# A query head's sums of squares by transposes and ScalarE's accumulation, in a fused two-layer encoder trunk

## Chip, cores and metric

One Trainium2 chip, one of its cores. The metric is the device time of one launch in microseconds (us), lower is better. Engines: PE is TensorE's matrix unit and PEld its weight load, DVE is VectorE, ACT is ScalarE, POOL is GpSimd, SP is SyncE. "Bank" is one of the eight 128x512 fp32 banks of PSUM.

## What is computed

Two token batches (512 prompt and 256 sample tokens, width 1024, taken together as 768 tokens) pass through two layers with the same weights. Layer 0 mixes by gated linear attention and a Fourier transform, layer 1 by grouped-query softmax attention; each is followed by a SwiGLU network. The change touches the attention of layer 1 alone:

```
h = rms_norm(x, norm_g)
q, k, v = split(h @ w_in)          # 8 query heads, 2 key and 2 value heads, 128 wide
q = rope(rms_norm(q, qn_g))        # norm over the 128 features of each head and token
k = rope(rms_norm(k, kn_g))
pr = softmax(q @ k.T * 128**-0.5)  # prompt over 512, sample over 256 tokens
x = x + (pr @ v) @ w_out
```

## The kernel before

All is kept with features on the partitions and the 768 tokens along the free dimension. A product in fp32 accuracy is three products of high and low parts (L574 to L576, or the helper's callers). In the stage touched here the input projection runs as 15 units, one of 128 output features each: two key heads, two value heads, eight query heads, and the first three tiles of the output projection. A unit is 48 products of 384 columns (fewer in the last three), cut into eight slots, 0 to 3 for the first half of the tokens and 4 to 7 for the second. The list PLAN says what else each engine does in a slot; every engine walks the same slots in order, waits in order, and each goes at its own pace, held by semaphores.

A query head h whose unit is done goes on beside the next units. Let `at` be the first slot of the unit after its own:
- slot at: VectorE has scaled the unit out of PSUM into `T[2 + i % 2]` (`evacuate_half`, L1949, one half in slot 4 of the unit and one in slot 0 of the next); ScalarE squares it into `T[1]` (`head_evacuate`, L1400).
- at+2, "sums": TensorE sums the squares of each token over the features with six products of `T[1]` against a column of ones (`head_sums`, L1010, in bank 3 for a query head), ScalarE takes the root (`head_root`, L1409), VectorE the reciprocal (`head_inverse`, L1959), which is later the scale of the softmax.
- at+4, "turn": VectorE finishes the rotary embedding (`turned`, L1965 and L1968), with a copy of the head that SyncE's DMAs brought with its quarters exchanged, and GpSimd's cosine part (L2074).
- at+8, "split": ScalarE (L1421) and GpSimd (L2076) split it into high and low parts.
- at+11 to at+16: six steps of 128 queries (four of the prompt, two of the sample). Scores on TensorE in banks 0 and 1 by turns, row maximum (`largest`, L1980, L1983) on VectorE, exponential with the row sum (`exponentials`, L1428) on ScalarE. One slot later VectorE scales the row (`normalized`, L1989, L1991).
- at+14 to at+19, "flip": TensorE transposes the scaled rows (`flip`, L1033), ScalarE copies them out (L1437). After them come the products with the values (L1043, in slots at+19 and at+21), ScalarE's copy (L1443) and VectorE's low part (L1997).

As a unit lasts eight slots, the scores of one head (slots 3 to 7 and 0 of a unit) and the sums and turn of the next head (slots 2 and 4 of the same unit) stand side by side. Within one slot VectorE takes the maximum and the softmax of the earlier head ahead of what belongs to the later head. ScalarE and VectorE also split the next unit's weights (`ahead`, L1128, L1492, after slot 2's other work in a query unit). The scores of step j wait until the exponential of step j-2 is done; a flip waits for the scaled row.

Of the kernel before, what the change touches and what calls it, by code (L numbers as in the profile page):

```python
# [24 lines left out]
ACT = mybir.ActivationFunctionType  # L25
# [4 lines left out]
P = 128  # L30
D = 1024
KT = D // P
SEQ, DEC = 512, 256
TOK = SEQ + DEC
TT = TOK // P
# [7 lines left out]
AH, KVH, HD = 8, 2, 128  # L43
# [21 lines left out]
QK = [(n, kind, j) for n, (kind, j, _) in enumerate(C_UNITS) if kind in "qk"]  # L65
# [13 lines left out]
BASE, _n = {}, 0  # L79
# [63 lines left out]
CHAIN = {"ab": 0, "o": 1, "ffn0": 1 + HEADS, "c": 2 + HEADS, "qk": 3 + HEADS, "ffn1": 3 + HEADS + len(QK)}  # L143
# [59 lines left out]
def _put(slot, *event):  # L203
    PLAN.setdefault(slot, []).append(event)


UNIT_OF = [n for n, _, _ in QK]
# [15 lines left out]
for _i, (_n, _kind, _j) in enumerate(QK):  # L223
    _at = 8 * (_n + 1)
    if _kind == "q":
        for _r in range(HEAD_STEPS):
            _put(_at + 11 + _r, "scores", _j * HEAD_STEPS + _r)
        for _r in range(HEAD_STEPS):
            _put(_at + 12 + _r, "softmax", _j * HEAD_STEPS + _r)
    _put(_at + 2, "sums", _i)  # L230
    if _kind == "k":
        _put(_at + 5, "broadcast", _i)
    _put(_at + (6 if _kind == "k" else 4), "turn", _i)
    _put(_at + 8, "split", _i)
SLOTS = max(max(PLAN), 8 * len(C_UNITS) + 2) + 1
# [14 lines left out]
def reads(n):  # L250

    return sum(COUNTED[:n + 1])


def trunk_kernel(nc, x_prompt, x_sample, ab_w_in, ab_w_out, c_w_in, c_w_out, w_gate, w_up, w_down,
                 columns, up_pad, tables, rope, dft, y_prompt, y_sample):
    ctx = ExitStack()
    with ctx:
        place = [-(-nc.sbuf_base // 32) * 32]

        def at(name, shape, offset, dt=F32):
            return nc.alloc_sbuf_tensor_at(name, [P, *shape], dt, offset=offset)

        def fresh(nbytes):
            place[0] += -(-nbytes // 32) * 32
            return place[0] - -(-nbytes // 32) * 32
# [26 lines left out]
        middle = at("middle", [FG, 2, 2], fresh(FG * 4 * 4))  # L293
        negmax = at("negmax", [2, 2], fresh(32))
        expsum = at("expsum", [2, 2], fresh(32))
        assert place[0] <= nc.sbuf_usable_end, (place[0], nc.sbuf_usable_end)
        ident, mask = tab[:, 0, :], tab[:, 1:3, :]

# [90 lines left out]
        def sem(name):  # L389
            return ctx.enter_context(nc.semaphore(name))  # L390
# [36 lines left out]
        wave_done, wave_hi, wave_lo = sem("wave_done"), sem("wave_hi"), sem("wave_lo")  # L427
        y_done = sem("y_done")
        silu_done, prod_done, act_hi, act_lo = sem("silu_done"), sem("prod_done"), sem("act_hi"), sem("act_lo")
        qk_sq, turn_landed, turn_scaled, rope_gained = sem("qk_sq"), sem("turn_landed"), sem("turn_scaled"), sem("rope_gained")  # L430
        qk_cos, qk_sum, qk_hi, qk_lo = sem("qk_cos"), sem("qk_sum"), sem("qk_hi"), sem("qk_lo")
        s_done, s_max, s_neg, s_exp, s_inv, s_norm = (sem("s_done"), sem("s_max"), sem("s_neg"), sem("s_exp"),
# [138 lines left out]
        def _(pe):  # L571
# [432 lines left out]

            def head_sums(i):
                pe.wait_ge(qk_sq, i + 1)
                bank = 3 if QK[i][1] == "q" else 0
                pe.wait_ge(root_done, CHAIN["qk"] + i)
                for m in range(TT):
                    last = pe.matmul(misc_ps[:, bank, 2 * m:2 * m + 2], T[1][:, m * P:(m + 1) * P], ones[:, :],  # L1010
                                     start=True, stop=True)
                last.then_inc(colsum_done, 1)

            def attention_scores(j):
                _, h, s0, ln, qt = STEPS[j]
# [31 lines left out]
            def between(slot):  # L1047
                for what, i in PLAN.get(slot, ()):
                    if what == "sums":
                        head_sums(i)  # L1050
                    elif what == "broadcast":
                        broadcast(CHAIN["qk"] + i)
                    elif what == "scores":
                        attention_scores(i)
                    elif what == "flip":
                        flip(i)
                    elif what == "values":
                        values(i)
                    elif what == "values_turn":
                        pe.wait_ge(unit_read, reads(BASE["c"] + slot // 8 - 1))  # L1060
                        if i:
                            pe.wait_ge(vT_read, HEADS + i)
                        for m in range(TT):
                            last = pe.transpose(unit_ps[:, 1, m // HT, (m % HT) * P:(m % HT + 1) * P],
                                                v_flat[i][:, m * P:(m + 1) * P], ident)
                        last.then_inc(vT_done, 1)
# [41 lines left out]
        def _(act):  # L1108
# [293 lines left out]
            def head_root(i):  # L1402

                g = CHAIN["qk"] + i
                act.wait_ge(colsum_done, g + 1)
                act.wait_ge(inv_done, g - 1)
                if QK[i][1] == "q":

                    act.activation(root[:, g % 2, :], misc_ps[:, 3, 0:2 * TT:2], ACT.Sqrt,  # L1409
                                   bias=cols[:, COL["eps_sum"]:COL["eps_sum"] + 1]).then_inc(root_done, 1)  # L1410
                else:
                    act.activation(root[:, g % 2, :], misc_ps[:, 0, 0:2 * TT:2], ACT.Sqrt, scale=1.0 / HD,
                                   bias=cols[:, COL["eps"]:COL["eps"] + 1]).then_inc(root_done, 1)

            def head_hi(i):
                if QK[i][1] == "k":
# [37 lines left out]
            for slot in range(SLOTS):  # L1454
                j = slot // 8 - 1
                if slot == 8 * (UNIT_OF[KVH] + 1) - 4:
                    gained_ropes("q", 2)
                for what, i in PLAN.get(slot, ()):
                    if what == "flip":
                        flipped(i)  # L1460
                if slot % 8 == 0 and j in UNIT_OF:
                    act.wait_ge(unit_read, reads(BASE["c"] + j))
                    head_evacuate(UNIT_OF.index(j), BASE["c"] + j)
                for what, i in PLAN.get(slot, ()):
                    if what == "sums":
                        head_root(i)
                    elif what == "split":
                        head_hi(i)
                    elif what == "scores":
                        exponentials(i)  # L1470
                    elif what == "values":
                        result_hi(i)
                    elif what == "values_turn":
                        values_turned(HEADS + i + 1, unit_ps[:, 1, :, 0:HALF], v_c[:, :, i * HD:(i + 1) * HD])
                if slot - PREP_SLOT.get(slot // 8 - 1, 0) in range(8, 8 * len(C_UNITS) + 1, 8):
                    ahead(BASE["c"] + j)
# [6 lines left out]
        def _(dve):  # L1483
# [450 lines left out]
            def evacuate_half(j, half):  # L1934
                n, (kind, k, _) = BASE["c"] + j, C_UNITS[j]
                ps = unit_ps[:, 0, half, 0:HALF]
                dve.wait_ge(unit_done if half else half_done, n + 1 if half else j + 1)
                if kind == "v":
                    done = dve.tensor_tensor(v_flat[k][:, half * HALF:(half + 1) * HALF], ps, rstd[:, half, :], ALU.mult)
                elif kind == "o":  # L1940
                    done = dve.tensor_tensor(x[:, k, half * HALF:(half + 1) * HALF], ps,
                                             x[:, k, half * HALF:(half + 1) * HALF], ALU.add)
                else:
                    i = UNIT_OF.index(j)
                    if i >= 2:
                        dve.wait_ge(qk_sq, i - 1)
                        dve.wait_ge(qk_cos, i - 1)
                        dve.wait_ge(turn_landed, 4 * 16 * (i - 1))
                    done = dve.tensor_tensor(T[2 + i % 2][:, half * HALF:(half + 1) * HALF], ps, rstd[:, half, :], ALU.mult)  # L1949
                done.then_inc(unit_read if half else half_read, 1)  # L1950
# [50 lines left out]
            for slot in range(SLOTS):  # L2001
                j = slot // 8
                if slot % 8 == 0 and 0 < j <= len(C_UNITS):
                    evacuate_half(j - 1, 1)
                elif slot % 8 == 4 and j < len(C_UNITS):
                    evacuate_half(j, 0)
                for what, i in PLAN.get(slot, ()):
                    if what == "sums":
                        head_inverse(i)
                    elif what == "turn":  # L2010
                        turned(i)
                    elif what == "scores":
                        largest(i)
                    elif what == "softmax":
                        normalized(i)
                    elif what == "result":
                        result_lo(i)
                if slot - PREP_SLOT.get(slot // 8 - 1, 0) in range(8, 8 * len(C_UNITS) + 1, 8):
                    ahead(BASE["c"] + j - 1)
# [140 lines left out]
```

## Time and profile before

| | us |
|---|---|
| median of 3 runs | 1642.14 (1639.72 to 1643.8) |
| the profiled execution's own time | 1640.27 |
| its span on the core | 1638.4 |
| PE busy / DVE / ACT / POOL | 1601.1 / 1046.5 / 662.5 / 81.1 |
| the six products of a head's sums, L1010 | 14.0 us busy in 120 records |

The span is the time from the first to the last instruction of the profiled execution; its own time adds what lies around it. An engine's busy time is the time in which at least one of its instructions ran. TensorE's records overlap, so the start of one to the start of the next says what it costs.

### The profile page before, as it was taken

The numbers are of one execution on the slowest core, as the hardware profiler recorded it, in microseconds if no ns is written. First come the engines' busy times: TensorE is split into PE (matmuls) and PEld (weight loads), VectorE is DVE, ScalarE is ACT, GpSimd is POOL, SyncE is SP. The second block draws the span as 40 slices with busy tenths as digits, with TensorE's granted clock in tenths as the row PEclk, the third lists the DMA queues.
The fourth block names the chain that finished last, engine by engine and source line by source line (L and its number), as shares of the span: only waits on it lengthen the run. The fifth ranks groups of instructions, "written<-read, shape, count | busy, mean of one in ns | idle before, by whom it ended". The sixth has DMA issues, their size and how long they took to land.

```text
span 1638.4 us, 23808 instructions
## 1 busy us (share of the span) xinstructions
PE 1601.1 (98%) x9444; PEld 1552.1 (95%) x9444; DVE 1046.5 (64%) x1620; ACT 662.5 (40%) x1068; POOL 81.1 (5%) x50
## 2 busy tenths in 40 slices
PE   6999899999999999999999999999999999999998
PEld 5999889989999999999999888798999999999998
DVE  5433665776776577477654666678767747756764
ACT  4532224553343244144332666555424414423431
POOL 3000100000000000000122122000000000000000
PEclk9999999999999999999999999999999999999999
DMA  4121002121222122212222211031222221221222
GB/s 139 52 65 53 26 27 65 53 77 52 78 78 78 52 78 79 77 52 71 80 70 79 66 44 39 12 91 52 65 80 63 84 71 52 71 84 52 78 77 78
DMA packets 197294, 108.12 MB, mean 66 GB/s; under 512 B 5536, under 2 KB 195104, under 8 KB 197184
## 3 DMA queue, kind: packets, MB, share of 16 engines
q1 hardware_dynamic: 195520, 104.61, 22.7%
q8 instruction: 76, 1.25, 0.3%
q0 software_dynamic: 288, 1.57, 0.3%
q10 hardware_dynamic: 1376, 0.42, 0.1%
q14 instruction: 34, 0.28, 0.1%
HBM read 99.51 MB, written 3.15 MB: 63 GB/s over the span
## 4 chain that ended last, share of the span: by engine, by line
PE 92%; DVE 4%; ACT 1%; issue 1%; DMA 1%; ACTq 0%; DVEq 0%
PE unit_ps L574 15%; PE unit_ps L576 14%; PE unit_ps L575 14%; PE unit_ps L876 13%; PE unit_ps L878 13%; PE unit_ps L877 13%; PE unit_ps L1043 2%; PE misc_ps L1010 1%; PE misc_ps L574 1%; PE misc_ps L576 1%; PE misc_ps L575 1%; PE unit_ps L769 1%; DMA w_raw<-in_ab_w_in 1%; DVE w_lo L1492 1%; DVE negmax L1980 1%
## 5 line engine op out<-in xcount | busy, mean ns | idle before, releaser
L876 PE MATMUL unit_ps<-h_pair,w_hi 128*128 128x384 f32 x1232 | 413.4, 336 | 6.1 <-ACT t L1351 3.7
L878 PE MATMUL unit_ps<-h_pair,w_lo 128*128 128x384 f32 x1232 | 412.2, 335 | 0.0
L877 PE MATMUL unit_ps<-h_pair,w_hi 128*128 128x384 f32 x1232 | 412.2, 335 | 0.0
L574 PE MATMUL unit_ps<-pair_b,w_hi 128*128 128x384 f32 x960 | 323.2, 337 | 6.5 <-DVE w_lo L1492 5.1
L576 PE MATMUL unit_ps<-pair_b,w_lo 128*128 128x384 f32 x960 | 321.3, 335 | 0.0
L575 PE MATMUL unit_ps<-pair_b,w_hi 128*128 128x384 f32 x960 | 321.3, 335 | 0.0
L876 PEld LDWEIGHTS unit_ps<-h_pair,w_hi 128*128 128x128 f32 x1232 | 231.3, 188 | 8.8 <-ACT t L1351 5.0
L877 PEld LDWEIGHTS unit_ps<-h_pair,w_hi 128*128 128x128 f32 x1232 | 231.3, 188 | 0.0
L878 PEld LDWEIGHTS unit_ps<-h_pair,w_lo 128*128 128x128 f32 x1232 | 231.3, 188 | 0.0
L574 PEld LDWEIGHTS unit_ps<-pair_b,w_hi 128*128 128x128 f32 x960 | 180.3, 188 | 8.8 <-DVE w_lo L1492 6.3
L1128 ACT ACTIVATE w_hi<-w_raw 128x1024 fp32r<-128x1024 f32 (+3 forms) x83 | 78.7, 948 | 257.8 <-PE unit_ps L576 194.1
L575 PEld LDWEIGHTS unit_ps<-pair_b,w_hi 128*128 128x128 f32 x960 | 180.3, 188 | 0.4
L576 PEld LDWEIGHTS unit_ps<-pair_b,w_lo 128*128 128x128 f32 x960 | 180.2, 188 | 0.0
L1865 DVE TENSOR_TENSOR t<-unit_ps,rstd 128x768 f32<-128x768 f32 x63 | 60.3, 958 | 158.5 <-PE unit_ps L576 158.5
L574 PE MATMUL unit_ps<-pair_a,w_hi 128*128 128x384 f32 x448 | 153.6, 343 | 3.5 <-DVE x L1868 2.0
L576 PE MATMUL unit_ps<-pair_a,w_lo 128*128 128x384 f32 x448 | 150.8, 337 | 0.0
L575 PE MATMUL unit_ps<-pair_a,w_hi 128*128 128x384 f32 x448 | 150.8, 337 | 0.0
L1137 ACT ACTIVATE w_hi<-w_sum 128x512 fp32r<-128x512 f32 x132 | 82.8, 628 | 155.8 <-DVE w_sum L1506 85.2
L1495 DVE TENSOR_TENSOR w_lo<-w_sum,w_hi 128x512 fp32r<-128x512 f32 x132 | 91.1, 690 | 85.0 <-ACT w_hi L1137 85.0
L1492 DVE TENSOR_TENSOR w_lo<-w_raw,w_hi 128x1024 fp32r<-128x1024 f32 (+3 forms) x83 | 97.0, 1169 | 33.2 <-ACT w_hi L1128 31.1
L574 PEld LDWEIGHTS unit_ps<-pair_a,w_hi 128*128 128x128 f32 x448 | 84.8, 189 | 6.3 <-DVE w_lo L1492 2.4
L575 PEld LDWEIGHTS unit_ps<-pair_a,w_hi 128*128 128x128 f32 x448 | 84.8, 189 | 1.1
(255 smaller groups left out, 2061.4 us busy)
## 6 DMA issues: line engine op xcount, KB each, us to landing
w_raw<-in_w_gate SPq DMA_DIRECT2D x22, 512.0 KB, 4.0
w_raw<-in_w_up SPq DMA_DIRECT2D x22, 512.0 KB, 5.2
w_raw_more<-in_w_gate SPq DMA_DIRECT2D x22, 512.0 KB, 4.0
w_raw_more<-in_w_up SPq DMA_DIRECT2D x22, 512.0 KB, 5.2
w_raw<-in_w_down SPq DMA_DIRECT2D x24, 384.0 KB, 3.6
w_raw_more<-in_w_down SPq DMA_DIRECT2D x24, 384.0 KB, 3.5
w_raw<-in_ab_w_in SPq DMA_DIRECT2D x16, 512.0 KB, 4.0
w_raw<-in_c_w_in SPq DMA_DIRECT2D x12, 512.0 KB, 3.8
```

Source lines behind the costliest of these rows:

```text
L574: pe.matmul(out, w_hi, m_hi, start=start, stop=False)
L575: pe.matmul(out, w_hi, m_lo, start=False, stop=False)
L576: return pe.matmul(out, w_lo, m_hi, start=False, stop=stop)
L876: pe.matmul(out, hi, m_hi, start=starts and k == 0, stop=False, skip_group_check=True)
L877: pe.matmul(out, hi, m_lo, start=False, stop=False, skip_group_check=True)
L878: last = pe.matmul(out, lo, m_hi, start=False, stop=k == HK - 1, skip_group_check=True)
L1043: last = pe.matmul(values_bank[:, 0:ln], v_c[:, s0 // P + m, kv * HD:(kv + 1) * HD], probsT[a % 2][:, m, 0:ln], start=m == 0, stop=m == ln ...
L1128: act.activation(unit_hi(n)[:, 0:tiles, 0:used], raws[slot][:, 0:tiles, 0:used], ACT.Copy).then_inc(hi_split, 1)
L1137: act.activation(whi[:, HALF_AT[n], :, :], source, ACT.Copy).then_inc(hi_split, 1)
L1492: dve.tensor_tensor(unit_lo(n)[:, 0:tiles, 0:used], raws[RAW_AT[n][0][0]][:, 0:tiles, 0:used], unit_hi(n)[:, 0:tiles, 0:used].bitcast(F32) ...
L1495: dve.tensor_tensor(wlo[:, HALF_AT[n], :, :], product_source(n), whi[:, HALF_AT[n], :, :].bitcast(F32), ALU.subtract).then_inc(lo_split, 1)
L1865: dve.tensor_tensor(two(T[1][:, :]), down_banks(layer, f), rstd[:, :, :], ALU.mult).then_inc(y_scaled, 1)
```

## The change

Key heads keep the path of before. For a query head:
- ScalarE's square of the whole head (L1400) and TensorE's six products against ones (L1010) are gone.
- In slot at+2 ("prompt_sums") TensorE transposes the four prompt tiles of the evacuated head into bank 3, token by token on the partitions; ScalarE squares each tile out of PSUM and lets its accumulator sum the row (four instructions).
- In slot at+4 ("sample_sums") TensorE transposes the two sample tiles into the same bank, once ScalarE has read it; ScalarE squares and sums these two, then takes the root, and VectorE the reciprocal. In that slot these stand after the earlier head's scores and softmax, and ahead of the turn.
- VectorE's evacuation into `T[2 + i % 2]` waits for the sample's transposes of the query head that was there, not for its square.

```diff
-    _put(_at + 2, "sums", _i)
     if _kind == "k":
+        _put(_at + 2, "sums", _i)
         _put(_at + 5, "broadcast", _i)
+    else:
+        _put(_at + 2, "prompt_sums", _i)
+        _put(_at + 4, "sample_sums", _i)
     _put(_at + (6 if _kind == "k" else 4), "turn", _i)
...
+            def queries_turned(i, sample):
+
+                pe.wait_ge(unit_read, reads(BASE["c"] + UNIT_OF[i]))
+                if sample or i > KVH:
+                    pe.wait_ge(q_summed, 2 * (i - KVH) + sample)
+                for m in range(SEQ // P, TT) if sample else range(SEQ // P):
+                    at_column = m % (SEQ // P) * P
+                    last = pe.transpose(misc_ps[:, 3, at_column:at_column + P], T[2 + i % 2][:, m * P:(m + 1) * P], ident)
+                last.then_inc(colsum_done if sample else q_turned, 1)
...
+            def query_sums(i, sample):
+
+                g = CHAIN["qk"] + i
+                if sample:
+                    act.wait_ge(colsum_done, g + 1)
+                else:
+                    act.wait_ge(q_turned, i - KVH + 1)
+                    act.wait_ge(colsum_done, CHAIN["qk"] + KVH)
+                for m in range(SEQ // P, TT) if sample else range(SEQ // P):
+                    at_column = m % (SEQ // P) * P
+                    last = act.activation(T[1][:, m * P:(m + 1) * P], misc_ps[:, 3, at_column:at_column + P], ACT.Square,
+                                          accum_out=q_sums[:, i % 2, m:m + 1])
+                last.then_inc(q_summed, 1)
+                if sample:
+                    act.wait_ge(inv_done, g - 1)
+                    act.wait_ge(q_summed, 2 * (i - KVH + 1))
+                    act.activation(root[:, g % 2, :], q_sums[:, i % 2, :], ACT.Sqrt,
                                    bias=cols[:, COL["eps_sum"]:COL["eps_sum"] + 1]).then_inc(root_done, 1)
...
-                if slot % 8 == 0 and j in UNIT_OF:
+                if slot % 8 == 0 and j in UNIT_OF[0:KVH]:
                     act.wait_ge(unit_read, reads(BASE["c"] + j))
                     head_evacuate(UNIT_OF.index(j), BASE["c"] + j)
...
                     if i >= 2:
-                        dve.wait_ge(qk_sq, i - 1)
+                        if i - 2 < KVH:
+                            dve.wait_ge(qk_sq, i - 1)
+                        else:
+                            dve.wait_ge(colsum_done, CHAIN["qk"] + i - 1)
...
                 for what, i in PLAN.get(slot, ()):
-                    if what == "sums":
+                    if what in ("sums", "sample_sums"):
                         head_inverse(i)
                     elif what == "turn":
                         turned(i)
```

## Rows read from the trace of the kernel before

**Rows 1.** The page: busy us of each engine, share of the span, instructions.

```profile
PE 1601.1 (98%) x9444; PEld 1552.1 (95%) x9444; DVE 1046.5 (64%) x1620; ACT 662.5 (40%) x1068; POOL 81.1 (5%) x50
```

**Rows 2.** Busy time by stretch: stretch, us, each engine's busy (count), clock, DMA.

```profile
941.80:961.55 19.75, 19.75 (x112) 16.98 (x111) 13.13 (x32) 13.36 (x27) 3.64 (x3) 1.00 0.18 48
...
1021.00:1040.00 19.00, 18.18 (x91) 14.12 (x91) 13.13 (x32) 13.29 (x27) 4.38 (x3) 1.00 0.06 17
```

**Rows 3.** Timeline of DVE, a middle head: start us, us, engine, line, what.

```profile
943.99 0.19 DVE L1959 RECIPROCAL q_scale<-root 128x6 f32<-128x6 f32 x1 [2.67 <-ACT root L1409]
...
948.73 0.69 DVE L1980 TENSOR_REDUCE negmax<-misc_ps 128x1 f32<-128x512 f32 x1 [2.29 <-PE misc_ps L576]
...
952.14 0.95 DVE L1965 TENSOR_TENSOR t<-t,ropes 128x768 f32<-128x768 f32 x1
...
955.04 0.49 DVE L1991 TENSOR_SCALAR sumsq<-sumsq,expsum 128x512 f32<-128x512 f32 x1
```

**Rows 4.** TensorE's waits in the attention stage (890 to 1060 us).

```profile
PE unit_ps L1043 <- DVE pair_b L1997: 0.4, 1, 0.4
...
PE misc_ps L1033 <- DVE upw L1991: 0.2, 1, 0.2
```

**Rows 5.** Timeline of PE around one head's sums.

```profile
896.50 1.40 PE L1010 MATMUL misc_ps<-ones,t 128*128 128x2 f32 x12
...
898.02 0.34 PE L575 MATMUL unit_ps<-pair_a,w_hi 128*128 128x384 f32 x1
898.19 0.34 PE L576 MATMUL unit_ps<-pair_a,w_lo 128*128 128x384 f32 x1
```

**Rows 6.** Timeline of PE around four transposes.

```profile
940.09 0.60 PE L1033 MATMUL unit_ps<-tab,t 128*128 128x128 f32 x4
...
940.70 0.34 PE L575 MATMUL unit_ps<-pair_a,w_hi 128*128 128x384 f32 x1
```

**Rows 7.** Timeline of ACT, a middle head.

```profile
942.40 1.28 ACT L1409 ACT_TABLE_LOAD   x1
943.69 0.27 ACT L1409 ACTIVATE root<-misc_ps,cols 128x6 f32<-128x6 f32 x1
...
951.67 0.78 ACT L1428 ACTIVATE sumsq<-misc_ps,negmax,q_scale 128x512 f32<-128x512 f32 x1 [0.58 <-DVE negmax L1983]
952.35 0.19 ACT L1428 ACTIVATION_READ_ACCUMULATOR sumsq<-misc_ps,negmax,q_scale 128x1 f32 x1
952.44 0.37 ACT L1443 ACTIVATE pair_b<-unit_ps 128x256 fp32r<-128x256 f32 x1
954.97 0.78 ACT L1428 ACTIVATE upw<-misc_ps,negmax,q_scale 128x512 f32<-128x512 f32 x1 [2.16 <-DVE negmax L1983]
...
959.11 0.84 ACT L1400 ACTIVATE t<-t 128x768 f32<-128x768 f32 x1
959.84 0.56 ACT L1428 ACTIVATE upw<-misc_ps,negmax,q_scale 128x256 f32<-128x256 f32 x1
...
960.38 0.84 ACT L1421 ACTIVATE pair_b<-t 128x768 fp32r<-128x768 f32 x1
```

**Rows 8.** Timeline of PE, the same head's scores and transposes.

```profile
948.53 0.33 PE L574 MATMUL unit_ps<-pair_a,w_hi 128*128 128x384 f32 x1
...
956.13 0.60 PE L1033 MATMUL unit_ps<-tab,sumsq 128*128 128x128 f32 x4
```

**Rows 9.** The chain that ended last, beside head 1's sums and scores.

```profile
907.76 1.06 ACT w_hi L1128
...
910.32 0.69 DVE negmax L1980
...
916.57 0.66 PE unit_ps L1033 x4
```

**Rows 10.** Timeline of PE, beside the first output unit (head 7's turn).

```profile
1026.31 0.33 PE L574 MATMUL unit_ps<-pair_b,w_hi 128*128 128x384 f32 x1
...
1033.31 0.66 PE L1033 MATMUL unit_ps<-tab,sumsq 128*128 128x128 f32 x4
```

More of the change, by code:

```diff
@@ L295, in trunk_kernel @@
         expsum = at("expsum", [2, 2], fresh(32))
+        q_sums = at("q_sums", [2, TT], fresh(64))
         assert place[0] <= nc.sbuf_usable_end, (place[0], nc.sbuf_usable_end)
@@ L429, in trunk_kernel @@
         silu_done, prod_done, act_hi, act_lo = sem("silu_done"), sem("prod_done"), sem("act_hi"), sem("act_lo")
+        q_turned, q_summed = sem("q_turned"), sem("q_summed")
         qk_sq, turn_landed, turn_scaled, rope_gained = sem("qk_sq"), sem("turn_landed"), sem("turn_scaled"), sem("rope_gained")
@@ L1006, in head_sums @@
                 pe.wait_ge(qk_sq, i + 1)
-                bank = 3 if QK[i][1] == "q" else 0
                 pe.wait_ge(root_done, CHAIN["qk"] + i)
                 for m in range(TT):
-                    last = pe.matmul(misc_ps[:, bank, 2 * m:2 * m + 2], T[1][:, m * P:(m + 1) * P], ones[:, :],
+                    last = pe.matmul(misc_ps[:, 0, 2 * m:2 * m + 2], T[1][:, m * P:(m + 1) * P], ones[:, :],
                                      start=True, stop=True)
                 last.then_inc(colsum_done, 1)
+            def queries_turned(i, sample):
[6 more added lines that the diff above has]
+                last.then_inc(colsum_done if sample else q_turned, 1)
             def attention_scores(j):
@@ L1050, in between @@
                         head_sums(i)
+                    elif what in ("prompt_sums", "sample_sums"):
+                        queries_turned(i, what == "sample_sums")
                     elif what == "broadcast":
@@ L1406, in head_root @@
                 act.wait_ge(inv_done, g - 1)
-                if QK[i][1] == "q":
-                    act.activation(root[:, g % 2, :], misc_ps[:, 3, 0:2 * TT:2], ACT.Sqrt,
+                act.activation(root[:, g % 2, :], misc_ps[:, 0, 0:2 * TT:2], ACT.Sqrt, scale=1.0 / HD,
+                               bias=cols[:, COL["eps"]:COL["eps"] + 1]).then_inc(root_done, 1)
+            def query_sums(i, sample):
[14 more added lines that the diff above has]
+                    act.activation(root[:, g % 2, :], q_sums[:, i % 2, :], ACT.Sqrt,
                                    bias=cols[:, COL["eps_sum"]:COL["eps_sum"] + 1]).then_inc(root_done, 1)
-                else:
-                    act.activation(root[:, g % 2, :], misc_ps[:, 0, 0:2 * TT:2], ACT.Sqrt, scale=1.0 / HD,
-                                   bias=cols[:, COL["eps"]:COL["eps"] + 1]).then_inc(root_done, 1)
             def head_hi(i):
@@ L1466, in _ @@
                         head_root(i)
+                    elif what in ("prompt_sums", "sample_sums"):
+                        query_sums(i, what == "sample_sums")
                     elif what == "split":
```

## The prediction

> **What bounds the kernel now.** I read the page first, by engine: TensorE is busy 98% of the span, VectorE 64%, ScalarE 40% [rows 1]. So TensorE time saved is worth its full length unless another engine makes it wait. The table of stretches comes next, one stretch from each head's sums to the next's [rows 2]: TensorE is full in a middle head and short of it by 0.8 us only in the last; the others look loose, VectorE at 13.13 of 19.75 us. That mean hides the shape, and the timelines show it: VectorE idles around the sums and then runs from the row scores (at 948.73) to the last softmax with hardly a gap [rows 3]. In the stage TensorE is twice recorded as waiting, 0.4 and 0.2 us [rows 4]. A head's period is therefore TensorE's work, but a packed VectorE half with little slack lies beside it. What matters is where the change puts ScalarE's root, because VectorE waits for that root in its own order.
>
> I call the six score rows of a head r0 to r5; they run in slots 3 to 7 and 0 of the unit. Slot 2 holds the sums of the *next* head, slot 4 its turn.
>
> **TensorE's saving.** Six sums against ones are 12 records. They start at 896.50; the second product after them starts at 898.02, and a product's pitch is 0.17, so they cost 1.52 - 0.17 = 1.35 us [rows 5]. Four transposes cost 940.70 - 940.09 - 0.17 = 0.44 us by the same measure [rows 6]. The change has six, in groups of four and two: 0.44 and, at the same 0.11 each, 0.22, which I take as 0.24 for the second group's own start. TensorE saves 1.35 - 0.68 = 0.67 us a head, 5.4 us for eight heads. Bounds for six transposes: 0.55 (half a product's pitch each) and 1.63, if nothing overlapped and each took its own recorded length, 0.60 - 3 x 0.11 = 0.27 [rows 6]; I take the row of four in this very stage.
>
> The Trainium skill (TensorE: Matmul & The Clock Gate, Part 4: PE-mode transpose) gives about 275 ns for a 128x128 transpose in a kernel. By that figure as an issue cost, six would take 1.65 us and TensorE would lose 0.3 us a head, 2.4 us in all; the row agrees with it as a duration only, since four follow each other in 0.44 us.
>
> **ScalarE's work.** Removed for a query head: the 128x768 square after the evacuation, 0.84 us. It stood off the path. Added: six squares of 128 columns out of PSUM, each with a read of the accumulator. No row shows one. The nearest are the exponentials, from PSUM with the same accumulator: 512 columns occupy ScalarE for 0.77 us to its next instruction, 256 for 0.54 (959.84 to 960.38); the read is over 0.10 after that (952.54 against 952.44) [rows 7]. On that line 128 columns occupy 0.43, and the read is over after 0.53. Bounds: 0.25 (a short copy and half a read) and 0.60 (square and read without overlap). Square needs no table of its own beside exp: the one at 959.11 stands between exponentials now, with no load [rows 7].
>
> **The step that decides: the root moves from slot 2 to slot 4.** Now ScalarE loads its table and takes the root at 942.40 to 943.96, and VectorE's reciprocal (L1959) follows at 943.99, in its idle time [rows 3, 7]. After the change the order by slot is: row maximum r1, softmax r0, *reciprocal of the root*, turn (L1965, L1968), row maximum r2, softmax r1. The root on ScalarE stands behind exponential r1 and two squares. I count from S, the end of the issue of scores r0 (now 948.53, where the products of slot 4 begin) [rows 8].
> - Exponential r1 starts at S+3.14 (951.67) and ScalarE is free at S+3.91 (952.44) [rows 7]. VectorE's chain from scores r0 to there is untouched.
> - Two squares: the second starts at S+4.34, its accumulator is read by S+4.87.
> - Table load 1.28 and root 0.27, with gaps as now: done at S+6.43. Reciprocal at S+6.46, turn from S+6.65.
> - The turn starts at S+3.61 (952.14) now [rows 3]. It and all behind it on VectorE come 3.04 us later: the end of softmax r1 goes from S+7.00 (955.53) to S+10.04.
> - TensorE's transposes of r1 (slot 7) need that. They start at S+7.60 (956.13) now [rows 8]; they will start at about S+10.1, 2.5 us later. The second group of transposes, 0.24, disappears in this wait.
>
> Queued behind the late turn: the exponential r2 waits for its maximum until S+9.5. ScalarE's return load of the exp table (1.28) runs from S+6.7 to S+8.0, after the result copy, and costs nothing as long as VectorE is the later one. Scores r4 need exponential r2 (over at S+10.35) at S+10.5; the transposes of r2 need its softmax (S+11.8) at S+11.9. Both just fit; a miss would cost 0.1 or 0.2 a head. From there on things run as now. VectorE's idle time lies after this stretch, so nothing is given back.
>
> **The sum.** S itself comes 1.35 - 0.44 = 0.91 us earlier after slot 2.
> - Head 0 has no scores beside its sums: -0.67.
> - Head 1: in the chain ScalarE's high parts of a weight tile (907.76) stand ahead of the first row maximum (910.32) [rows 9], with VectorE's low parts between. The high parts will stand behind four squares: transposes from 906.16 done at 906.8, squares until 908.50, so 0.74 later. The transposes of r1 (916.57) already wait for VectorE. So +0.74 + 3.04 = +3.8.
> - Heads 2 to 6: 2.51 - 0.91 = +1.60 each, +8.0.
> - Head 7 runs beside a shorter unit: transposes of r1 at 1033.31, 7.0 after S = 1026.31, so with no slack [rows 10]. +3.04 - 0.91 = +2.1.
>
> Sum +13.2 us. The profiled execution took 1640.27 us (span 1638.4): 1653.5. It lies 1.9 below the median of the runs, from which the sum gives 1655.4. I put 1654.5.
>
> At no cost: the new wait for the prompt's squares ahead of the second group (over at about S-3.4 in heads 2 to 7, needed at S+1.75; in head 1, 908.6 against 910.1; priced at TensorE's wait if ScalarE were 2 us behind); the wait of the evacuation for the transposes instead of the square (they end most of a unit earlier); the earlier exponential r0, whose table load falls away (0.55 sooner, but VectorE reaches softmax r0 no earlier); DMAs, none of which moves.
>
> The table loads are in the chain at the rows' price: 1.29 from the end of the copy before to the root [rows 7]. The Trainium skill (ScalarE: Activation LUTs, What ACT_TABLE_LOAD costs) adds a drain of about 1.38 us to each 1.28 us load. Here the 1.28 agrees and no drain shows. With it the chain would grow by another 1.4 us in each of seven heads, and the sum would be near +23.
>
> **Rivals.**
> - *Faster: the late root is covered.* If VectorE's wait fitted in slack, only TensorE's saving would be left: -5.4, so 1636.7 from the median. For it: the mean load of VectorE (13.13 of 19.75). Against it: the slack of softmax r1 is 956.13 - 955.53 = 0.6, and the added chain is 3.04. It decides from the point at which squares, load and root together take under 0.8 us; the load alone is 1.28. 8%.
> - *No change: the wait is real but about half.* At 0.25 a square the steady head costs +1.25, not +1.60; the total is still +10. To come to zero the stall must fall from 2.5 to near 0.9, by a shorter chain than any row allows. 7%.
> - *Slower than forecast: ScalarE becomes second bound.* With squares at 0.60 or more (+0.17 for each of 18 on a path: +3) and the two close fits missed, or a drain at the loads, the sum is +18 to +23: 1660 to 1665. Against it: ScalarE idles 2.16 us ahead of exponential r2 now [rows 7], enough for its return load. 8%.
> - *Slower as forecast*, by the root's move: 77%. With the squares' bounds: 18 x 0.18 = 3.2 down, 18 x 0.17 = 3.1 up, and 1.4 for missed fits: 1650 to 1660.
>
> That the change doesn't do what it says I rule out: the sums against ones are gone for query heads by its text.
>
> **Numbers.** 0.3%, about what a measurement of this kernel tells from no change, is 4.9 us: 1637.2 to 1647.1 counts as same. Faster 0.08, same 0.07, slower 0.85. The range takes the forecast with its bounds and reaches a little toward the half-sized stall and the slower rival: 1646 to 1661.
>
> **What would show it.** TensorE's waits should list its transposes (L1033) on VectorE's scaling (L1991), some 2 us seven times, where 0.2 stands now. The period of heads 2 to 6 should be 21.3 us, not 19.75. VectorE should wait for the root after softmax r0, some 2.9 us, before the turn. Two table loads a head should stand between exponentials r1 and r2. Squares should take 0.35 to 0.55 each. Wrong would be: no wait at those transposes (then -5), a wait at the sample's transposes or the scores (ScalarE late, not VectorE), or squares far from 0.43.

## The result, and the profile after

The changed kernel takes 1656.32 us in the median (1655.48 to 1658.11, 4 runs), the kernel before in the same session 1642.97 (1639.72 to 1645.09): 13.35 us slower, ratio 1.0084 (95% interval 1.0068 to 1.0099). The forecast was 1654.5; its sum of +13.2 laid on the median gives 1655.4.

The page after, by engine (its span is 1653.6 us, its own time 1655.48):

```profile
PE 1600.5 (97%) x9396; PEld 1549.7 (94%) x9396; DVE 1048.9 (63%) x1620; ACT 673.0 (41%) x1158; POOL 81.2 (5%) x50
```

TensorE's busy time hardly changed and its share fell by a point [rows 1], so most of the loss is waiting. TensorE's waits in the attention stage say where (line numbers are the changed kernel's: L1047 is the transposes of scaled rows, L2026 VectorE's scaling, L1057 the products with the values):

```profile
PE unit_ps L1047 <- DVE sumsq L2026: 14.9, 7, 2.8
PE misc_ps L579 <- ACT t L1458: 0.5, 1, 0.5
PE unit_ps L1057 <- DVE pair_b L2032: 0.4, 2, 0.2
PE misc_ps L1047 <- DVE upw L2026: 0.2, 1, 0.2
PE misc_ps L1047 <- DVE sumsq L2026: 0.2, 1, 0.2
```

Seven waits of 14.9 us together at one place, the transposes of r1: one for each head whose sums stand beside scores. Before, no wait is recorded there; the 0.2 us of [rows 4] belongs to the transposes of r2 (tile `upw`), which record 0.2 us here too. A middle head now lasts 21.07 us, not 19.75 [rows 2], and TensorE is idle for 1.8 of them (busy time by stretch, columns as before):

```profile
948.43:969.50 21.07, 19.28 (x107) 16.20 (x106) 13.61 (x32) 14.24 (x38) 3.64 (x3) 1.00 0.17 45
```

The same head on ScalarE. L1458 is the exponential, L1436 the accumulated square, L1442 the root:

```profile
957.40 0.78 ACT L1458 ACTIVATE sumsq<-misc_ps,negmax,q_scale 128x512 f32<-128x512 f32 x1 [1.10 <-DVE negmax L2018]
958.07 0.19 ACT L1458 ACTIVATION_READ_ACCUMULATOR sumsq<-misc_ps,negmax,q_scale 128x1 f32 x1
958.17 0.27 ACT L1436 ACTIVATE t<-misc_ps 128x128 f32<-128x128 f32 x1
958.32 0.20 ACT L1436 ACTIVATION_READ_ACCUMULATOR t<-misc_ps 128x1 f32 x1
958.42 0.27 ACT L1436 ACTIVATE t<-misc_ps 128x128 f32<-128x128 f32 x1
958.57 0.21 ACT L1436 ACTIVATION_READ_ACCUMULATOR t<-misc_ps 128x1 f32 x1
958.86 1.28 ACT L1442 ACT_TABLE_LOAD   x1
960.15 0.30 ACT L1442 ACTIVATE root<-q_sums,cols 128x6 f32<-128x6 f32 x1
960.36 0.36 ACT L1473 ACTIVATE pair_b<-unit_ps 128x256 fp32r<-128x256 f32 x1
960.74 1.28 ACT L1458 ACT_TABLE_LOAD   x1
963.40 0.78 ACT L1458 ACTIVATE upw<-misc_ps,negmax,q_scale 128x512 f32<-128x512 f32 x1 [1.38 <-DVE negmax L2018]
```

and on VectorE and TensorE:

```profile
957.47 0.49 DVE L2026 TENSOR_SCALAR t<-t,expsum 128x512 f32<-128x512 f32 x1
960.48 0.19 DVE L1994 RECIPROCAL q_scale<-root 128x6 f32<-128x6 f32 x1 [2.53 <-ACT root L1442]
960.59 0.93 DVE L2000 TENSOR_TENSOR t<-t,ropes 128x768 f32<-128x768 f32 x1
...
963.47 0.49 DVE L2026 TENSOR_SCALAR sumsq<-sumsq,expsum 128x512 f32<-128x512 f32 x1
```

```profile
948.43 0.60 PE L1025 MATMUL misc_ps<-tab,t 128*128 128x128 f32 x4
...
954.26 0.33 PE L579 MATMUL unit_ps<-pair_a,w_hi 128*128 128x384 f32 x1
...
964.01 0.66 PE L1047 MATMUL unit_ps<-tab,sumsq 128*128 128x128 f32 x4 [1.79 <-DVE sumsq L2026]
```

S is 954.26 here. Exponential r1, two squares, table load and root follow without a gap to speak of; VectorE ends softmax r0 and is idle for 2.53 us until the root is there; only then comes the turn (960.59, S+6.33, against S+3.61 before), and softmax r1 ends at 963.96, S+9.70. The transposes of r1 wait for it for 1.79 us. The exp table's return load ends at 962.02, 1.38 us before the exponential is wanted, so it costs nothing here.

The stage by head, from the first transposes (before: products against ones) of one head to those of the next, and for head 7 to its last product with values, read from TensorE's timeline:

| head | before | after | difference | forecast |
|---|---|---|---|---|
| 0 | 9.66 | 9.01 | -0.65 | -0.67 |
| 1 | 15.88 | 19.89 | +4.01 | +3.8 |
| 2 | 19.76 | 21.45 | +1.69 | +1.6 |
| 3, 4, 5 | 19.75, 19.75, 19.76 | 21.07, 21.06, 21.07 | +1.3 each | +1.6 each |
| 6 | 18.51 | 20.30 | +1.79 | +1.6 |
| 7 | 41.81 | 44.57 | +2.76 | +2.1 |
| all | 164.88 | 178.42 | +13.54 | +13.2 |

The whole difference of the medians is in this stage. Head 6 holds two short waits more, 0.23 and 0.18 us at the transposes of r2 and r4 (1028.98 and 1031.66): the softmax is late for them too. Heads 1 and 7 hold something that the forecast did not have. TensorE's granted clock (the column after the engines') in head 1, after 2.80 us of waiting that ended at 919.94:

```profile
920.00:921.00 1.00, 1.00 (x9) 1.00 (x10) 0.93 (x4) 0.92 (x4) 0.00 (x0) 1.00 0.00 0
921.00:922.00 1.00, 1.00 (x5) 1.00 (x4) 0.95 (x4) 1.00 (x3) 0.00 (x0) 0.50 0.00 0
...
923.00:924.00 1.00, 1.00 (x6) 1.00 (x5) 0.00 (x0) 0.37 (x1) 0.00 (x0) 0.50 0.00 0
924.00:925.00 1.00, 1.00 (x7) 1.00 (x6) 0.69 (x3) 0.25 (x2) 0.00 (x0) 0.80 0.65 154
925.00:926.00 1.00, 1.00 (x9) 0.97 (x8) 0.67 (x4) 1.00 (x3) 0.00 (x0) 1.00 0.59 141
```

It falls to 0.50 (1.2 of 2.4 GHz) 1.1 us after work resumed and is back 3.4 us later. From the transposes of r1 to the next head's first transposes TensorE takes 926.98 - 919.94 = 7.04 us in head 1 and 969.50 - 964.01 = 5.49 in a middle head: this drop costs 1.55 us.

In head 7, after a wait of 2.83 us, the clock falls at about 1047.3, just before the transposes can start, and is back at 1050.7:

```profile
1047.46 1.11 PE L1047 MATMUL unit_ps<-tab,sumsq 128*128 128x128 f32 x4 [2.83 <-DVE sumsq L2026]
```

```profile
1047.00:1048.00 1.00, 0.54 (x3) 0.54 (x4) 1.00 (x3) 1.00 (x3) 0.00 (x0) 0.65 0.00 0
```

From there to the last product with values are 1076.50 - 1047.46 = 29.04 us, and 1061.38 - 1033.31 = 28.07 in the kernel before [rows 10], so this drop costs 0.97. The two together cost 2.5 us. There is none in the heads that wait 1.8 or 2.15 us.

### The profile page after: what moved, and what is told of

Its sections match the earlier page's. It is cut to its first block, busy times and chain, and to the rows that moved or that the text cites. A ratio compares the mean times of both kernels' runs of the same rounds, so it can differ in the third digit from the quotient of the medians.

```text
span 1653.6 us, 23809 instructions
## 1 busy us (share of the span) xinstructions
PE 1600.5 (97%) x9396; PEld 1549.7 (94%) x9396; DVE 1048.9 (63%) x1620; ACT 673.0 (41%) x1158; POOL 81.2 (5%) x50
## 4 chain that ended last, share of the span: by engine, by line
PE 89%; DVE 5%; ACT 2%; issue 2%; DMA 1%; ACTq 0%; DVEq 0%
PE unit_ps L579 14%; PE unit_ps L581 14%; PE unit_ps L580 14%; PE unit_ps L881 13%; PE unit_ps L882 12%; PE unit_ps L883 12%; PE unit_ps L1057 2%; DVE negmax L2015 1%; PE unit_ps L774 1%; PE unit_ps L1047 1%; PE misc_ps L579 1%; PE misc_ps L581 1%; DMA w_raw<-in_ab_w_in 1%; PE misc_ps L580 1%; PE misc_ps L828 0%
```

## The experiments

Each ran beside the kernel before on the same chip; ratios are to it. The changed kernel's 1656.32 us is of the first session, whose kernel before took 1642.97, against 1641.93 and 1642.32 beside the experiments: a difference from the changed kernel's median can be off by a microsecond, and that of the stages stands beside it where it matters. "Stage" is the time of the last row of the table, in the profiled execution. Where the stage starts at the end of slot 2, the profiled executions reach it at moments up to 7 us apart (894.91 to 901.67), though nothing ahead of it differs, so stages are compared and not the spans of single profiles.

### The root at the end of slot 2

```diff
-        _put(_at + 4, "sample_sums", _i)
+        PLAN.setdefault(_at + 3, []).insert(0, ("sample_turn", _i))
+        _put(_at + 2, "sample_sums", _i)
...
                     ahead(BASE["c"] + j)
+                for what, i in PLAN.get(slot, ()):
+                    if what == "sample_sums":
+                        query_sums(i, True)
...
                     ahead(BASE["c"] + j - 1)
+                for what, i in PLAN.get(slot, ()):
+                    if what == "sample_sums":
+                        head_inverse(i)
```

TensorE does its transposes at "sample_turn", ScalarE and VectorE their parts at "sample_sums".

> All six transposes and squares stay, but the sample's two transposes stand at the head of slot 3, and ScalarE's two squares and the root, and VectorE's reciprocal, stand at the end of slot 2, where both engines idle. Theory (the root's place behind exponential r1 is the loss; the transposes save 0.67 us a head): the wait at the transposes of r1 is gone, the period of heads 2 to 6 is 19.1 us, the time is 4 to 5 us below before (ratio 0.997). Rival (transposes and six accumulated squares are themselves dearer than the products against ones): still 5 us or more above before.

Measured: 1641.28 against 1641.93, ratio 0.9997 (0.9987 to 1.0006), stage 163.92. The 13 us are gone with the same transposes, squares and roots, so the rival falls: it is the place. But the period is 19.53, not 19.1, and most of the saving is missing. TensorE's timeline, a middle head:

```profile
939.61 0.60 PE L1026 MATMUL misc_ps<-tab,t 128*128 128x128 f32 x4
...
940.93 0.34 PE L582 MATMUL unit_ps<-pair_a,w_lo 128*128 128x384 f32 x1
941.53 0.41 PE L1026 MATMUL misc_ps<-tab,t 128*128 128x128 f32 x2 [0.27 <-ACT t L1437]
941.78 3.60 PE L1058 MATMUL unit_ps<-probs_t,v_c 128*128 128x512 f32 x8
```

The sample's transposes now wait 0.27 us in heads 0 to 6, and 0.93 in head 7, for ScalarE to have read the prompt's out of the bank. From the product ahead of them to the one behind pass 941.78 - 940.93 = 0.85 us.

### The prompt's part one slot earlier still

```diff
-        _put(_at + 2, "prompt_sums", _i)
+        _put(_at + 1, "prompt_sums", _i)
```

> The kernel with the root at the end of slot 2, and the prompt's transposes and squares one slot earlier still (slot 1). In that kernel TensorE waited 0.27 us at the sample's transposes for ScalarE's last prompt square, and its period was 19.53 where 19.1 was expected. Theory (that short wait ate most of the saving): the wait goes in all heads but the last, the period is 19.1 us, the stage from the first sums to the last product with values lasts 4 to 5 us less than before's 164.9, ratio 0.997 to 0.998. Rival (two groups of transposes cost 0.2 us more than the rows of four had said, whatever the wait): the period stays at 19.4 to 19.5 and the ratio at 1.000.

Measured: 1637.18 against 1642.32, ratio 0.9964 (0.9950 to 0.9978). The period is 954.13 - 935.04 = 19.09. With one slot of products counted to both (before's stage starts at the end of slot 2, this one at the end of slot 1, 1.04 us earlier), the stage is 160.96 against 165.92, 5.0 us less. From the product ahead of the sample's transposes to the one behind pass 938.02 - 937.62 = 0.40 us, 0.45 less than with the wait, and that is the whole difference of the periods. TensorE's waits in the stage and ScalarE's timeline:

```profile
PE misc_ps L1026 <- ACT t L1437: 1.0, 1, 1.0
```

```profile
938.43 0.31 ACT L1437 ACTIVATE t<-misc_ps 128x128 f32<-128x128 f32 x1
...
939.17 1.28 ACT L1443 ACT_TABLE_LOAD   x1
940.46 0.30 ACT L1443 ACTIVATE root<-q_sums,cols 128x6 f32<-128x6 f32 x1
...
942.76 1.28 ACT L1459 ACT_TABLE_LOAD   x1
944.05 0.78 ACT L1459 ACTIVATE t<-misc_ps,negmax,q_scale 128x512 f32<-128x512 f32 x1
```

Of the new waits one is left, beside the short unit of head 7. Squares, root and both table loads lie where ScalarE was idle, and exponential r0 starts as late as ever for its load, as in the kernel before. This version beats both kernels: it is the change with its whole saving, 0.66 us in each middle head. Head 1 gains more (14.53 us against 15.88), and head 7 nothing, by its wait of 0.96 us.

### The turn ahead of the reciprocal

```diff
-        _put(_at + 4, "sample_sums", _i)
-    _put(_at + (6 if _kind == "k" else 4), "turn", _i)
+        _put(_at + 4, "turn", _i)
+        _put(_at + 4, "sample_sums", _i)
+    if _kind == "k":
+        _put(_at + 6, "turn", _i)
```

> One edit in the changed kernel: in slot 4 VectorE does the turn first and the reciprocal of the root after it. Theory: VectorE still waits for the root (done at S+6.2), but with the turn behind it, so the row maximum of r2 comes 0.9 us late and not 2.7. TensorE then waits 0.1 us at the transposes of r1 and 0.4 us at scores r4, because exponential r2 stands behind the return load of the exp table until S+7.8. The time falls by 11 to 14 us from the changed kernel, to within 2 us of before. Rival (ScalarE's late chain is the bound and VectorE's order does not matter): the time stays within 3 us of the changed kernel.

Measured: 1641.90 against 1641.93, ratio 1.0000 (0.9990 to 1.0011), 14.4 us under the changed kernel; stage 164.61, 13.8 under. Only VectorE's order differs. Its timeline (L2005 ends the turn, L1996 is the reciprocal, L2017 the row maximum r2):

```profile
934.63 0.96 DVE L2005 TENSOR_TENSOR t<-t,t 128x768 f32<-128x768 f32 x1
936.26 0.19 DVE L1996 RECIPROCAL q_scale<-root 128x6 f32<-128x6 f32 x1 [0.67 <-ACT root L1444]
936.37 0.67 DVE L2017 TENSOR_REDUCE negmax<-misc_ps 128x1 f32<-128x512 f32 x1
```

The wait for the root is 0.67 us instead of 2.53, since the turn's 1.9 us run while ScalarE works. The transposes of r1 wait in heads 1 and 7 alone (0.91 and 0.99 us); in the middle heads TensorE waits 0.24 us at scores r4 instead, and the period is 19.68. The rival falls.

### The reciprocal out of the slots in use

```diff
+        _put(_at + 10, "inverse", _i)
...
-                    if what in ("sums", "sample_sums"):
+                    if what in ("sums", "inverse"):
                         head_inverse(i)
```

> The changed kernel with VectorE's reciprocal moved out of slot 4 to slot 2 of the next unit, where VectorE idles; ScalarE's squares, root and loads stay in slot 4. Theory: VectorE then waits for nothing in slots 3 to 7; what is left is ScalarE's return load, which holds exponential r2 until S+7.8 and TensorE's scores r4 for 0.2 us (as with the turn first). Period of heads 2 to 6 near 19.7, ratio 0.999 to 1.001. Rival (ScalarE's chain matters beyond VectorE's wait): period over 20.3, ratio over 1.003.

Measured: 1641.85 against 1642.32, ratio 0.9995 (0.9986 to 1.0004); period 19.68, stage 164.40. All of VectorE's wait is taken away and the time is that of the turn first, so what is left is ScalarE's part:

```profile
PE misc_ps L580 <- ACT upw L1459: 3.8, 7, 1.1
```

```profile
952.28 0.78 ACT L1459 ACTIVATE sumsq<-misc_ps,negmax,q_scale 128x512 f32<-128x512 f32 x1 [1.10 <-DVE negmax L2019]
...
955.62 1.28 ACT L1459 ACT_TABLE_LOAD   x1
956.92 0.78 ACT L1459 ACTIVATE upw<-misc_ps,negmax,q_scale 128x512 f32<-128x512 f32 x1
```

Exponential r2 stands right behind the return load: with exponential r1 at 952.28 = S+3.14, S is 949.14 and it starts at S+7.78, and scores r4 wait 0.39 us for it in each middle head. That uses up most of what the transposes save (0.07 us of 0.66 is left in the period). Taking the reciprocal this far away gains nothing over putting it behind the turn (1641.90).

### No table loads for the root

```diff
-                    act.activation(root[:, g % 2, :], q_sums[:, i % 2, :], ACT.Sqrt,
-                                   bias=cols[:, COL["eps_sum"]:COL["eps_sum"] + 1]).then_inc(root_done, 1)
+                    act.activation(root[:, g % 2, :], q_sums[:, i % 2, :], ACT.Copy).then_inc(root_done, 1)
```

This kernel leaves out the square root in the softmax scale of the query heads.

> The changed kernel with a copy in place of the square root for the query heads, so that no table is loaded for it or after it; the softmax scale then lacks the square root. Everything keeps its place. Theory: of the chain to the late root only the load's 1.29 us goes, so TensorE's wait falls from 1.8 to about 0.5 us a head, and the time by 9 us, to 1.002 to 1.004 of before. With a drain at each load, as a page has it, it would fall by more than 15 us. Rival (the squares or the transposes are the loss): it falls by less than 3 us.

Measured: 1644.35 against 1641.93, ratio 1.0016 (1.0006 to 1.0026): 12 us under the changed kernel, 3 more than expected; stage 166.33, 12.1 under. In the middle heads TensorE waits 0.42 us at the transposes of r1, 1.37 less than with the loads:

```profile
959.84 0.66 PE L1047 MATMUL unit_ps<-tab,sumsq 128*128 128x128 f32 x4 [0.42 <-DVE sumsq L2025]
```

VectorE waits 1.16 us for the root, not 2.53, so the load, at about its 1.28 us, is the larger half of that wait. No stretch of a microsecond in this stage shows a clock under 0.9, so both drops are gone: seven heads at 1.37 are 9.6, and with the 2.5 us of the drops 12.1, the stage's difference. The Trainium skill (ScalarE: Activation LUTs, What ACT_TABLE_LOAD costs) counts a drain of about 1.38 us beside each load. The rows here do not have it: TensorE's wait changed by the load's 1.28 and the 0.09 by which the copy is shorter than the root.

### Each square twice

```diff
+                    act.activation(t_more[:, m * P:(m + 1) * P], misc_ps[:, 3, at_column:at_column + P], ACT.Square,
+                                   accum_out=q_more[:, i % 2, m:m + 1])
                     last = act.activation(T[1][:, m * P:(m + 1) * P], misc_ps[:, 3, at_column:at_column + P], ACT.Square,
```

> The changed kernel with each accumulated square done twice (the second copy goes to tiles that nobody reads). Theory: a square occupies ScalarE for 0.25 us; two more stand in the chain of each of seven heads, four more in head 1 ahead of the weights' high parts, so 18 x 0.25 = 4.5 us more than the changed kernel, about 1.011 of before. Rival (squares are covered): no change from the changed kernel.

Measured: 1668.80 against 1641.93, ratio 1.0156 (1.0140 to 1.0173): 12.5 us over the changed kernel, where 4.5 were expected; stage 189.33, 10.9 over. The waits grew as said, by 0.5 in the middle heads, but some periods by 2.07. TensorE's timeline and granted clock in two heads with nearly the same wait (the square's extra time is the same in both):

```profile
972.16 0.66 PE L1049 MATMUL unit_ps<-tab,sumsq 128*128 128x128 f32 x4 [2.31 <-DVE sumsq L2030]
...
979.19 0.60 PE L1027 MATMUL misc_ps<-tab,t 128*128 128x128 f32 x4
...
995.30 0.66 PE L1049 MATMUL unit_ps<-tab,sumsq 128*128 128x128 f32 x4 [2.27 <-DVE sumsq L2030]
...
1000.78 0.60 PE L1027 MATMUL misc_ps<-tab,t 128*128 128x128 f32 x4
```

```profile
974.00:975.00 1.00, 1.00 (x5) 0.90 (x5) 0.93 (x5) 1.00 (x4) 0.00 (x0) 0.50 0.00 0
...
997.00:998.00 1.00, 1.00 (x10) 0.97 (x9) 0.93 (x5) 1.00 (x4) 0.00 (x0) 1.00 0.03 8
```

From the transposes of r1 to the next head's first: 979.19 - 972.16 = 7.03 us with the clock at 0.50, 1000.78 - 995.30 = 5.48 at 1.00, so 1.55 for this drop. The clock falls in six heads here (1, 2, 3, 5, 6 and 7), four more than in the changed kernel. In head 6 it falls after a wait of 2.27 us, the length that left it alone in head 4; there the drop costs 1.1 (1045.83 - 1040.03 = 5.80 against 1031.93 - 1027.21 = 4.72). Three drops of 1.55 and this one are 5.7 us; with the 4.5 of the squares and 0.44 in head 0, where the sample's transposes now wait for ScalarE, that is 10.7 of the 10.9 measured. The other 1.6 us of the medians are not in this stage.

### The old sums in the late slot

```diff
-    _put(_at + 2, "sums", _i)
+    _put(_at + (2 if _kind == "k" else 4), "sums", _i)
```

> The kernel before with one edit: the six products against ones, the root and the reciprocal move from slot 2 to slot 4, no transposes and no accumulated squares. Theory: the root is done at S+5.6 and the turn starts at S+5.7, 2.1 us later than before; the products stand between scores r1 and the transposes of r1 and fill 1.35 us of that, so TensorE waits only about 0.2 us a head there. Heads 2 to 6 lose 0.2 us each, head 1 2.1, head 7 0.8: 4 us over before, ratio 1.002 to 1.003. Rival (the loss belongs to the transposes and squares, not to the place): same as before within 0.1%.

Measured: 1646.38 against 1642.32, ratio 1.0022 (1.0013 to 1.0031), 4.1 us, stage not comparable in its start; the period is 20.06 and 20.04, +0.3. VectorE in a middle head:

```profile
955.78 0.49 DVE L1991 TENSOR_SCALAR t<-t,expsum 128x512 f32<-128x512 f32 x1
958.19 0.19 DVE L1959 RECIPROCAL q_scale<-root 128x6 f32<-128x6 f32 x1 [1.92 <-ACT root L1409]
958.30 0.93 DVE L1965 TENSOR_TENSOR t<-t,ropes 128x768 f32<-128x768 f32 x1
```

With S = 952.57 the turn starts at S+5.73, 2.12 us later than before. The place costs time without any transpose or accumulated square, as forecast. It costs less than in the changed kernel because the turn comes 0.6 us sooner without the squares, and because the products against ones (954.31 to 955.57) now stand ahead of the transposes of r1 and fill part of the wait.

## Why the prediction was right

- **TensorE's saving**, 0.67 a head: right. Head 0 shows -0.65, the best version 0.66 in each middle head.
- **The root's move decides**: right, by place and by chain. VectorE waits for the root after softmax r0 (2.53 us, 2.9 forecast), the transposes of r1 are seven times late, and the turn alone put first takes 14.4 us away.
- **The chain's terms**: the two squares were mis-sized. I took 0.43 us each from the exponentials; they occupy ScalarE for 0.25 (958.17 to 958.42), the lower bound. By the prediction's own list, squares far from 0.43 were a sign of being wrong, and this one came. The second's read is over at S+4.52 instead of S+4.87. Against that 0.08 us pass between read and table load. Root done S+6.19 (forecast 6.43), turn S+6.33 (6.65), softmax r1 S+9.70 (10.04), so +1.3 in heads 3 to 5, not +1.6. In head 1 the four prompt squares delay the weights' high parts by next to nothing: they start at 908.74, 1.65 after the transposes, against 1.60 before [rows 9], where I had 0.74. The first maximum even comes 0.26 us sooner (3.90 against 4.16).
- **What the sum left out**: the clock. Two drops, 1.55 us in head 1 and 0.97 in head 7, are 2.5 us that no step of the prediction had.
- **How near the total came is luck**: at 0.25 a square my steps gave +10.0, 3.2 under the forecast. The clock (2.5), the 0.08 us in each of seven heads (0.6), head 2 (0.35) and head 6 (0.4) bring that to 13.9, and head 1 without its drop costs 0.3 less than the steps say: 13.5, as measured. The direction and the place of the loss do not hang on this.
- **Close fits**: I said that scores r4 and the transposes of r2 both just fit, and that a miss costs 0.1 or 0.2 a head. They fit in heads 3 to 5; in head 6, beside a shorter unit, the transposes of r2 and r4 miss by 0.23 and 0.18 us.
- **Laid to no cost**: the wait for the prompt's squares ahead of the sample's transposes was indeed free in the changed kernel; it is not when the two groups stand one slot apart, as the first experiment showed at 0.27 us recorded and 0.44 of period. The return load of the exp table was free as long as VectorE was later; once it is not, scores r4 wait 0.39 us a head. A wait of 0.51 us of scores r2 in head 1 for exponential r0 was not foreseen; it lies ahead of the longer wait and is no part of the sum.
- **Head 2** waits 2.15 and not 1.79 us. VectorE's turn starts 0.26 us late there, for a reason that the profile calls issue. The same 0.26 stands in head 2 of the three other kernels whose turn waits for a late root (no table loads, each square twice, the old sums late) and in none of the rest; what it is stays open.

## What to carry to other kernels

Work that two engines do for a later step should be put where both idle, not where its operands first come free: here one wait in VectorE's program order was worth 14 us, and the change, with the prompt's part one slot earlier and the root two, is 5 us faster than what it replaced. When a mean load says an engine has room, read its timeline between two waits of the bound engine; the slack was 0.6 us of a 19.75 us period. Price a delay from the first row after the moved wait to the row the bound engine needs, and ask at each fix what is late next: the return load, then the bank, then nothing.

## What the runs showed of the hardware beyond what I expected

- After some of TensorE's longer waits in this stage its granted clock was 0.50 for 3.4 us each time. The fall came between just before work resumed (1047.3 for 1047.46) and 1.6 us after (1041.6 for 1040.03). It followed waits of 2.31 us and more each time, a wait of 2.27 once (1040.03) and once not (995.30), and no wait of 2.15 or 1.8. A drop cost 1.5 to 1.55 us in heads 1 to 5, and 1.0 to 1.1 in heads 6 and 7. What decides between two waits of the same length no run here settles.
- An accumulated square of 128 columns out of PSUM takes 0.27 us and its accumulator read 0.20, and a pair of them occupies ScalarE for 0.25, since the next square starts inside the read before it.
- A recorded wait of 0.27 us ahead of two transposes cost 0.44 us of period (19.53 against 19.09), all of it between the product ahead and the one behind (0.85 against 0.40).
- Between 20 and 100 us of the span the granted clock was 1.00 in the profile of before and 0.94 in that with each square twice, whose stage began 5.2 us later. Single profiles of one program part differ by that much at the start.
